# Feeding a hybrid encoder layer transposed, unnormed input, with the norms' roots applied at the outputs

### What does this kernel compute?

```python
# x (1, 512, 2048), mem (1, 256, 2048), float32; 6 forgetting heads, 6 GDN heads, 4 memory heads, 128 wide
def rms_norm(x, gain):
    y = x * lax.rsqrt(jnp.mean(x * x, axis=-1, keepdims=True) + NORM_EPS)
    return y * gain

u = rms_norm(h, norm_mix)
p = u @ w_in                     # q, k, v of every head, forget gates, z, a, beta
fq, fk = rms_norm(fq, fox_q_norm), rms_norm(fk, fox_k_norm)
o_fox = forgetting_attention(fq, fk, fv, log_sigmoid(ff + fox_f_bias))
o_gdn = gated_deltanet(gqkv, gz, ga, gb, ...)     # causal conv, chunked delta rule
mk, mv = jnp.split(rms_norm(mem, mem_norm) @ w_mem_kv, 2, axis=-1)
o_mem = memory_attention(rms_norm(mq, mem_q_norm), rms_norm(mk, mem_k_norm), mv)
h = h + concat(o_fox, o_gdn, o_mem) @ w_out
gate, up = jnp.split(rms_norm(h, norm_ffn) @ w_gate_up, 2, axis=-1)
h = h + (silu(gate) * up) @ w_down
```

### What does the change do?

The host transposes each core's tokens and the memory. The device loads the tokens as eight pieces of 512 KB, one for each unit of group 0, alternating with that group's weights; the slices are split from SBUF with no norm applied. ScalarE squares the raw slices. After group 0, TensorE sums the squares over the partitions: 16 matmuls with a stationary tile of 32 columns of ones, in four column tiles of one bank, and one more matmul over the four partial sums. The reciprocal roots of the tokens multiply the keys and values when they are taken from PSUM (by VectorE, where ScalarE copied the keys), the own queries in ScalarE's copy, and the gates. The memory goes the same way one group later. The second forgetting head moves from group 7 to group 1, ahead of the memory heads. The two halves of the split tokens lie side by side for each slice, so that a 1 MB buffer comes free with every unit of the last group, and the mask is loaded again for each forgetting head.

```diff
-GROUPS = [("fox", 0)] + [("mem", h) for h in range(N_MEM)] + \
-         [("gdn", 0), ("gdn", 1), ("fox", 1), ("fox", 2), ("gdn", 2), ("gdn", 3), ("fox", 3), ("fox", 4), ("fox", 5),
+GROUPS = [("fox", 0), ("fox", 1)] + [("mem", h) for h in range(N_MEM)] + \
+         [("gdn", 0), ("gdn", 1), ("fox", 2), ("fox", 3), ("gdn", 2), ("gdn", 3), ("fox", 4), ("fox", 5),
           ("gdn", 4), ("gdn", 5)]
 N_GROUPS = len(GROUPS)
+MEM_END = 1 + max(n for n, (kind, _) in enumerate(GROUPS) if kind == "mem")
...
-MEM_AT = {11: (0, 1, 2, 3), 12: (4, 5), 13: (6, 7)}
+MEM_SQ_AT = VPG + 1
+MEM_SUMS_AT = VPG + 5
+MEM_AT = {VPG + 6: 0, VPG + 8: 1, VPG + 10: 2, VPG + 12: 3}
...
-EARLY_AT = [40, 46, 52, 60, 68, 93, 97, 101]
+EARLY_AT = [52, 56, 60, 64, 68, 93, 97, 101]
...
-        x_hi = place("x_hi", KD * SEQ, F32R)[:, :].rearrange("p (k t) -> p k t", k=KD)
-        x_lo = place("x_lo", KD * SEQ, F32R)[:, :].rearrange("p (k t) -> p k t", k=KD)
+        x_hl = place("x_hl", 2 * KD * SEQ, F32R)[:, :].rearrange("p (k s t) -> p k s t", k=KD, s=2)
+        x_hi, x_lo = x_hl[:, :, 0], x_hl[:, :, 1]
...
+        x_parts, x_sums, x_col_sums = bank[7], bank[6], bank[5][:, 0:2]
+        mem_parts, mem_sums = bank[7][:, 0:MEM_LEN], bank[7][:, MEM_LEN:2 * MEM_LEN]
...
-        places = {f"big{i}": two(big_raw, i // 2 + RAW_BIG // 2 * (i % 2)) for i in range(RAW_BIG)}
+        places = {f"big{i}": two(big_raw, i) for i in range(RAW_BIG)}
...
-                if place == "own0":
-
-                    sp.wait_ge(unit_done, UPG * (1 + N_MEM))
+                if place in ("extra0", "own0"):
+
+                    sp.wait_ge(unit_done, UPG * MEM_END)
                 if place == "spare":
 
-                    sp.wait_ge(sem("x_turned"), KD)
+                    sp.wait_ge(sem("raw_sums"), 3)
                 if place[:-1] == "big":
 
-                    sp.wait_ge(unit_done, OUT_UNIT0 - UPG + 2 * (int(place[-1]) // 2 + 1))
+                    sp.wait_ge(unit_done, OUT_UNIT0 - UPG + int(place[-1]) + 1)
...
-            x_v = x.rearrange("(t p) c -> p t c", p=P)
-            for t in range(TT):
-                sp.dma_start(tokens[:, t, :], x_v[:, t, :]).then_inc(sem(f"x_in{t}"), 16)
-
+            def load_x(j):
+                sp.dma_start(res_t[:, 1024 * j:1024 * j + 1024], x_t[j]).then_inc(sem(f"x_in{j}"), 16)
+
+            X_AT = {0: (0, 1), 1: (2,), 2: (3, 4), 3: (5, 6), 4: (7,)}
             for b in range(N_PROJ):
                 load(b)
+                for j in X_AT.get(b, ()):
+                    load_x(j)
+                if b == UPG - 1:
+                    sp.dma_start(extra_raw[:, :], mem_t).then_inc(sem(f"x_in{UPG - 1}"), 16)
...
-            def x_transpose(k):
-
-                pe.wait_ge(sem("x_split"), k - 4)
-                for t in range(TT):
-                    last = turn(k, t)
-                last.then_inc(sem("x_turned"), 1)
...
+            def squares_by_quarter(parts, sq, per):
+
+                tiles = 1024 // per
+                for k in range(KD):
+                    q = k % 4
+                    last = mm(parts[32 * q:32 * q + 32, :], K["ones"][:, 0:32], sq[k // tiles][:, per * (k % tiles):per * (k % tiles) + per],
+                              start=(k < 4), stop=(k >= KD - 4))
+                last.then_inc(sem("raw_sums"), 1)
+
+            def input_sums():
+
+                pe.wait_ge(sem("raw_parts"), 1)
+                mm(x_sums, K["ones"], x_root, start=True, stop=True)
+                for rows_, col, t0 in ((slice(0, P), 0, SEQ - P), (slice(0, OWN), 1, OWN0), (slice(OWN, P), 1, OWN0)):
+                    last = mm(x_col_sums[rows_, col:col + 1], x_root[:, t0:SEQ], K["ones"][:, 0:1], start=True, stop=True)
+                last.then_inc(sem("raw_sums"), 1)
+
+            def memory_sums():
+                pe.wait_ge(sem("raw_parts"), 2)
+                mm(mem_sums, K["ones"], mem_root, start=True, stop=True).then_inc(sem("raw_sums"), 1)
+
+            def gates(ks):
 
                 pe.wait_ge(sem("gate_w_split"), 1)
-                pe.wait_ge(sem("x_split"), KD)
-                for k in range(KD):
+                pe.wait_ge(sem("input_split"), KD)
+                for k in ks:
                     w = wg[:, k, 0:WG_LO + NG]
                     mm(bank[3][0:WG_LO + NG, :], w, x_hi[:, k, :], start=(k == 0), stop=False)
                     last = mm(bank[3][0:WG_LO + NG, :], w, x_lo[:, k, :], start=False, stop=(k == KD - 1))
-                last.then_inc(sem("gates_ready"), 1)
+                if ks[-1] == KD - 1:
+                    last.then_inc(sem("gates_ready"), 1)
...
             pe.wait_ge(sem("ident_in"), 16)
-            for t in range(TT):
-                pe.wait_ge(sem("x_normed"), t + 1)
-                for k in range(5):
-                    last = turn(k, t)
-                    if t == TT - 1:
-                        last.then_inc(sem("x_turned"), 1)
             for t in range(OUT_VISIT0):
                 u, half = divmod(t, 2)
-                if half == 0:
-                    for k in (2 * u + 5, 2 * u + 6):
-                        if k < KD:
-                            x_transpose(k)
                 unit_half(u, half)
-                for j in MEM_AT.get(t, ()):
-                    mem_transpose(j)
                 if t == VPG - 1:
-                    gates()
+                    pe.wait_ge(sem("raw_squared"), UPG)
+                    squares_by_quarter(x_parts, x_sq, SEQ)
+                    gates(range(6))
+                    input_sums()
+                    gates(range(6, KD))
+                if t == MEM_SUMS_AT:
+                    pe.wait_ge(sem("raw_squared"), UPG + 4)
+                    squares_by_quarter(mem_parts, mem_sq, MEM_LEN)
+                if t == MEM_SUMS_AT + 1:
+                    memory_sums()
...
-            for t in range(TT):
-                act.wait_ge(sem(f"x_in{t}"), 16)
-                link(fn(scratch[:, :], tokens[:, t, :], ACT.Square, accum_out=ssx[:, t:t + 1]))
-                if t == 0:
-                    act.wait_ge(sem("ident_in"), 16)
-                    act.dma_start(prm[:, :], par).then_inc(sem("par_in"), 16)
-                inv_root(rx[:, t:t + 1], ssx[:, t:t + 1], 1.0 / D_MODEL).then_inc(sem("rx_ready"), 1)
-            hi_half(0)
-            hi_half(1)
...
+            def x_split(j):
+
+                act.wait_ge(sem(f"x_in{j}"), 16)
+                for k in (2 * j, 2 * j + 1):
+                    fn(x_hi[:, k, :], x_raw[:, k, :], ACT.Copy, scale=A["norm_mix"][:, k:k + 1]).then_inc(sem("input_hi"), 1)
+
+            def x_square(j):
+                fn(x_sq[j], res_t[:, 1024 * j:1024 * j + 1024], ACT.Square).then_inc(sem("raw_squared"), 1)
...
+            def input_roots():
+
+                act.wait_ge(sem("raw_sums"), 1)
+                fn(x_root, x_parts, ACT.Copy).then_inc(sem("raw_parts"), 1)
+                act.wait_ge(sem("raw_sums"), 2)
+                act.wait_ge(sem("ident_in"), 16)
+                link(fn(own_root, x_col_sums, ACT.Ln, scale=1.0 / (32 * D_MODEL), bias=eps))
+                fn(own_root, own_root, ACT.Exp, scale=-0.5)
+                inv_root(x_root, x_sums, 1.0 / (32 * D_MODEL)).then_inc(sem("norm_roots"), 1)
+
+            def mem_square(j):
+                if j == 0:
+                    act.wait_ge(sem(f"x_in{UPG - 1}"), 32)
+                fn(mem_sq[j], extra_raw[:, 1024 * j:1024 * j + 1024], ACT.Square).then_inc(sem("raw_squared"), 1)
+
+            def memory_parts():
+                act.wait_ge(sem("raw_sums"), 3)
+                fn(mem_root, mem_parts, ACT.Copy).then_inc(sem("raw_parts"), 1)
+
+            def memory_roots():
+                act.wait_ge(sem("raw_sums"), 4)
+                inv_root(mem_root, mem_sums, 1.0 / (32 * D_MODEL)).then_inc(sem("norm_roots"), 1)
 
             def mem_split(j):
-                act.wait_ge(sem("mem_turned"), j + 1)
-                for k in (2 * j, 2 * j + 1):
-                    fn(um_hi[:, k, :], mem_bank(j)[:, (k % 2) * 256:(k % 2) * 256 + 256], ACT.Copy,
-                       scale=A["mem_norm"][:, k:k + 1]).then_inc(sem("mem_hi_done"), 1)
-
-            def take_k(n, kind, h):
-
-                k_free(act, n)
-                act.wait_ge(sem("k_sums"), n + 1)
-                w = MEM_LEN if kind == "mem" else SEQ
-                dst = cin_k[:, HALO:] if kind == "gdn" else tiles_of(n).k_all[:, 0:w]
-                fn(dst, bank[1][:, 0:w], ACT.Copy).then_inc(sem("bank1_taken"), 1)
+                for k in range(4 * j, 4 * j + 4):
+                    fn(um_hi[:, k, :], mem_raw[:, k, :], ACT.Copy, scale=A["mem_norm"][:, k:k + 1]).then_inc(sem("input_hi"), 1)
...
+                fn(own_tok, bank[0][:, 0:OWN_W], ACT.Copy, scale=own_root[:, col:col + 1]).then_inc(sem("own_copied"), 1)
...
+                    if h > 0:
+                        act.wait_ge(sem("fox_max"), h)
+                    act.dma_start(tl.ncb, mask).then_inc(sem("nc_row_in"), 16)
...
+            def x_split(j):
+
```

(213 more changed lines are left out.)

17 lines of the change are left out of this document (2 added, 15 removed).

### Where does the old version spend its time?

The page is one execution under the profiler, slowest core; times in us unless marked ns, Lnnn a source line. Parts: engine busy times, 40 slices in busy tenths (PEclk is TensorE's granted clock), DMA queues, the critical chain, the costliest instruction groups (busy, mean ns, idle before and its releaser), DMA issues.

```text
span 941.8 us, 12034 instructions; the slowest of 8 cores (936.3 to 941.8 us)
## 1 busy us (share of the span) xinstructions
PE 802.6 (85%) x5044; PEld 508.9 (54%) x5044; DVE 324.8 (34%) x555; ACT 270.6 (29%) x459; POOL 57.0 (6%) x85
## 2 busy tenths in 40 slices
PE   2998899999999999999999888999676666666656
PEld 1778899888777888777776453333111111111111
DVE  3666866468454567353464512000000000000000
ACT  5754557455354355233333201100000000000000
POOL 0320000001110001110100200000000000000000
PEclk9997999999999999999999959999999999999999
DMA  9635578665434341323429999999999999999996
GB/s 285 211 114 146 171 225 258 198 199 174 136 97 139 117 143 46 113 55 114 140 76 307 346 344 325 330 343 349 339 334 345 342 339 340 342 346 333 344 343 228
DMA packets 40966, 223.11 MB, mean 237 GB/s; under 512 B 5467, under 2 KB 5723, under 8 KB 21201
## 3 DMA queue, kind: packets, MB, share of 16 engines
q1 hardware_dynamic: 37760, 216.55, 69.6%
q10 hardware_dynamic: 3153, 5.80, 2.0%
HBM read 221.77 MB, written 0.56 MB: 236 GB/s over the span
## 4 chain that ended last, share of the span: by engine, by line
PE 55%; DMA 34%; DVE 8%; ACT 2%; issue 1%; SPq 0%; ACTq 0%; DVEq 0%
PE psum L624 11%; DMA w_raw<-in_w_down 11%; PE psum L625 9%; PE psum L626 9%; PE psum L637 9%; DMA w_raw<-in_w_gate_up 7%; DMA out_raw<-in_w_gate_up 4%; DMA big_raw<-in_w_gate_up 3%; DMA split_raw<-in_w_gate_up 3%; DMA own_raw<-in_w_down 3%; PE psum L896 2%; DMA tokens<-in_x 2%; PE psum L880 1%; PE psum L643 1%; PE psum L642 1%
## 5 line engine op out<-in xcount | busy, mean ns | idle before, releaser
L624 PE MATMUL psum<-x_hi,w_hi 128*128 128x512 f32 x384 | 160.1, 417 | 0.6 <-ACT work L1092 0.6
L625 PE MATMUL psum<-x_lo,w_hi 128*128 128x512 f32 x384 | 151.0, 393 | 0.0
L1043 ACT ACTIVATE w_hi<-w_raw 128x1024 fp32r<-128x1024 f32 (+1 forms) x128 | 118.0, 923 | 101.2 <-PE psum L643 40.5
L1353 DVE TENSOR_TENSOR w_lo<-w_raw,w_hi 128x1024 fp32r<-128x1024 f32 x88 | 108.0, 1229 | 47.2 <-ACT w_hi L1043 47.1
L1655 DVE TENSOR_TENSOR act_prod<-psum,work 128x256 f32<-128x256 f32 x11 | 4.7, 425 | 321.7 <-ACT work L1333 321.7
L626 PE MATMUL psum<-x_hi,w_lo 128*128 128x512 f32 x224 | 88.4, 394 | 0.0
L1328 ACT ACTIVATE work<-psum,small 128x512 f32<-128x512 f32 x11 | 7.6, 688 | 269.2 <-PE psum L637 269.2
L624 PEld LDWEIGHTS psum<-x_hi,w_hi 128*128 128x128 f32 x384 | 72.7, 189 | 19.5 <-issue 5.2
L625 PEld LDWEIGHTS psum<-x_lo,w_hi 128*128 128x128 f32 x384 | 72.9, 190 | 11.2
L637 PE MATMUL psum<-big_raw,work 128*64 128x512 f32 x232 | 54.7, 601 | 23.2 <-DMA big_raw<-in_w_gate_up 23.2
L626 PE MATMUL psum<-x_hi,w_hi 128*128 128x512 f32 x160 | 62.6, 392 | 0.0
(11 more groups left out here) (297 smaller groups left out, 1132.5 us busy)
## 6 DMA issues: line engine op xcount, KB each, us to landing
w_raw<-in_w_proj SPq DMA_DIRECT2D x108, 512.0 KB, 3.9
big_raw<-in_w_gate_up SPq DMA_DIRECT2D x29, 1024.0 KB, 32.9
big_raw<-in_w_down SPq DMA_DIRECT2D x19, 1024.0 KB, 33.4
tokens<-in_w_gate_up SPq DMA_DIRECT2D x17, 1024.0 KB, 33.4
split_raw<-in_w_gate_up SPq DMA_DIRECT2D x12, 1024.0 KB, 31.1
extra_raw<-in_w_gate_up SPq DMA_DIRECT2D x10, 1024.0 KB, 33.5
big_raw<-in_w_out SPq DMA_DIRECT2D x8, 1024.0 KB, 12.1
w_raw<-in_w_gate_up SPq DMA_DIRECT2D x8, 1024.0 KB, 32.1
```

The costliest lines, as they stand in the source:

```text
L624: mm(dst, ahi, bhi, start=first, stop=False)
L625: mm(dst, ahi, blo, start=False, stop=False)
L1043: fn(split_slots(u)[0], raw_unit(u), ACT.Copy).then_inc(hi_done, 1)
L1353: tt(lo, raw_unit(u), hi.bitcast(F32), ALU.subtract).then_inc(lo_done, 1)
```

### How fast was the old version?

| what | value |
|---|---|
| median of three runs | 945.15 us |
| the profiled execution's own time | 943.61 us |
| its span on the slowest core | 941.8 us (cores 936.3 to 941.8) |
| TensorE busy, share of the span | 802.6 us, 85% |
| VectorE, ScalarE, GpSimd busy | 324.8, 270.6, 57.0 us |
| mean rate of the DMA engines | 237 GB/s |
| chain that ended last | PE 55%, DMA 34%, DVE 8%, ACT 2% |
| loads of 1 MB of w_gate_up and w_down | 31 to 33 us from issue to landing |
| eight transposes of 128 x 128 (L646) on the chain | 0.88 us |
| a matmul with 512 columns, start to start (L624 to L626) | 0.23 us |
| the last gdn pair's result and the last units of the output projection on the chain | 577.81 and 578.22 us |

### Did it help?

New time over old: 0.990, so faster.

The changed kernel takes 935.99 us (median of four, 934.79 to 936.33) where the kernel before takes 945.15: 0.990 of it, 95% interval 0.9888 to 0.9913. That is 9.2 us saved, or 1.0%, where 20 us were forecast.

The account below looks back on a forecast made before the run. TensorE bounds the projections and the weight stream the end. 20.5 us gained at the gates, less about 7 and 2, left 11.5; plus 6 and 2 for buffers, about 20 us saved: 925 us, range 916 to 937.

Parts of the forecast that it names:

- the earlier start: Start of the projections: first product at about 10.5 us instead of 27.4, 17 us sooner.
- The lead at group 1: Behind the gates: 20.5 us gained at the gates, less about 7 us for work that joins them.
- the transposes inside group 0: Group 0: without its transposes, at 0.88 us for eight, some 3.5 us more go.
- Loads: Group 0: its transpose gain holds unless the interleaved loads hold the group up; no size given.
- The tokens' sums and the gates: After group 0: square matmuls 3.7 us, sums 1.4 and some 2 of waiting join the gates, about 7 us.
- The step that failed: Group behind the gates: a 512-column group hides the gates' side work, 6 us of about 7 lost come back.
- the memory's sums: Memory's square sums, one group after the tokens': they cost 2 us.
- The 2 us for buffers freed unit by unit: Last group's weight buffers: releasing them unit by unit gains 2 us.
- a saving ahead of it reaches the end: Weight stream at the end: released by the projections' progress, so time saved ahead reaches the end nearly whole.
- the case held for 0.44: Whole kernel: time within 2% of the kernel before, chance 0.44.
- a gain of the order: Group behind the gates: the 512-column group put there wins back 6 us.
- a cost of the sums: The memory's sums: a cost of 2 us, counted separately from the gain of the order.

Follow-up runs that it names:

- the four variants on the second chip: Changed kernel with all input awaited (ratio 1.0036), without the memory's norm (0.9839), with loads spread (0.9867); kernel before with only the new order of heads (0.9918).
- both profiles: The changed kernel run again as it is (936.33 us, shortest of five), and the changed kernel with buffers released in pairs (ratio 0.9945).

### Why was the prediction right in direction and too large?

The kernel became 9.2 us faster because the projections start 18.45 us sooner. It did not become 20 us faster because the second group of the projections (group 1, the second forgetting head) then loses most of that lead: it takes 12.35 us longer than the same group in the kernel before with only the order of heads changed.

- **The main cause, the earlier start, was forecast rightly.** The prediction let the first product come at 10.5 us, 17 us sooner, because nothing waits for four token tiles to be squared, scaled and turned. It came at 10.1 us in the median, 18.45 us sooner. With ScalarE made to await all input, and the rest of the change kept, the kernel took 1.0036 of the time before instead of 0.990: about 13 us, more than the whole 9.2 us.
- **The lead at group 1 came out nearly as forecast, with luck.** The prediction had 13.5 us there; it is 14.55. It counted 3.5 us for the transposes inside group 0, the first group, but they were worth twice that: with all input awaited, so that no load held the group up, TensorE ran 28 us from its first product to the end of the group, where it ran 35 before (68 transposes at 0.11 us are 7.5 us). Loads then took 4.6 us back, which the prediction had allowed for without pricing: the weight block issued at 7.0 us landed at 26.5, behind token pieces that later units use, and TensorE waited 3.1 us on the slowest core. The Trainium skill ("DMA: Bandwidth & Descriptors", section "Queues, rings and completion order") says that each DMA engine consumes its descriptors in ring order; by that, pieces issued ahead stand in front, and the run agrees: with one piece issued for each block, the median wait fell from 2.85 to 0.45 us and the ratio from 0.990 to 0.9867, 3 us. The tokens' sums and the gates took 5.8 us more than the gates before, where 7 were counted.
- **The step that failed is group 1.** The prediction counted 6 us back there, from idle time and lowered clock that a 512-column group would hide, and only 2 us for the memory's sums. The first half is a real effect: the new order alone, put into the kernel before, removed all of the 4.6 us of idle time and 3.4 us of lost clock in group 1 and made the kernel 7.9 us faster (ratio 0.9918). But the change fills the same group with work that earlier ended in group 0: the memory's squares, sums, roots and splits. TensorE was idle 6.6 us and lost 3.05 us to the clock there, so nothing came back. Against the kernel with the new order alone, which does the same heads in group 1, the lead fell from 14.75 to 2.4 us inside this one group. So everything in the change but the order was worth only some 2 to 3 us in the end (0.990 against 0.9918, with intervals that overlap, and 3.4 us at the end of group 15, the last).
- **The memory's sums were sized by their matmuls alone.** The prediction's 2 us are near the 2.5 us that these matmuls take, but their chain through ScalarE and VectorE adds waits of 2.1 and 2.5 us, and the clock falls behind them. With the memory's norm left out, group 1 was 7.05 us shorter and the ratio 0.9839, 5.8 us. That is over half of the 12.35 us. Of the rest most is TensorE standing idle: 4.1 us of idle time were left in group 1 in that run. Of these 2.2 us are a wait with another cause, 2.1 us in the changed kernel: the keys are now taken by VectorE with a multiplication, where ScalarE copied them, and stand there behind the first head's work. This is read from VectorE's timeline; no run put the copy back.
- **The 2 us for buffers freed unit by unit did not come.** From the end of the last group to the end of the kernel it is 430.0 us before and 429.9 after; on another chip 430.2, and 431.0 with the release in pairs put back, while single cores differ by up to 5 us. The stream of weights moves some 340 GB/s to the end in all of them, so a saving ahead of it reaches the end, as forecast: a lead of 9.75 us at the end of group 15 was 8.45 at the end of the same executions, and 9.2 in the medians of all.
- **The chances and the range.** 935.99 us lies inside 916 to 937 near its edge, in the case held for 0.44. The prediction added a gain of the order to a cost of the sums as if they were independent. They share one group, and what one freed the other filled.

### What carries over to other kernels?

When work is moved off the start, ask which later stage receives it, and draw up that stage's chain engine by engine instead of pricing the moved matmuls: here 2.5 us of matmuls for the memory's sums cost 7 us of their group. A wide matmul group behind a serial stretch hid it fully here, but no longer when a second serial stretch was moved in beside it. And loads issued early through one queue can delay those that are needed first: issuing them in the order of the units that use them gave back 3 us.

### What did the runs show of the hardware beyond what was expected?

- The clock fell to the lower of its two levels (1.2 and 2.4 GHz) behind short gaps. In the kernel before, TensorE was busy 2.74 of 5 us at 75 to 80 us, and the granted clock was 0.51 in the 10 us that followed; with only the order of heads changed it was busy throughout, and the clock stayed at 1.00.
- The changed kernel's profile shows a third level between the two. Windows of its slowest core:

```profile
584.00:598.00 14.00, 14.00 (x58) 4.58 (x56) 0.47 (x3) 2.43 (x4) 0.00 (x0) 0.81 0.99 332
600.00:603.00 3.00, 3.00 (x18) 1.00 (x16) 0.41 (x1) 0.00 (x0) 0.00 (x0) 1.00 1.03 317
605.00:618.00 13.00, 13.00 (x54) 4.16 (x51) 0.42 (x1) 1.07 (x2) 0.00 (x0) 0.81 1.00 340
```

The kernel before had 1.00 in these stretches. The Trainium skill ("TensorE: Matmul & The Clock Gate", section "Seeing it yourself") tells of a peak-current limit that takes a whole die to 13/16 of the clock within about 5 to 20 us of a third core's starting dense matmuls and holds it there while they last. The level agrees, 0.81. The condition does not: from 100 to 500 us TensorE was busy 394 to 396 of 400 us on all eight cores of this chip, at a mean granted clock of 1.00, and 0.81 came in stretches of 5 to 15 us, nearly all of them behind the projections. None of the four variants on the second chip shows the level; on the third both profiles do. It cost nothing that the end shows, as the DMA share is 0.99 to 1.00 there at 332 to 340 GB/s.
- The weight stream differed by chip. The kernel before took 945.15 us on the first and 951.78 on the second, so only ratios compare across them. From the end of group 15 to the end it was 435 to 437 us in the four variants on the second chip and 430 to 431 on the others, with 337 to 339 GB/s from 700 to 900 us against 341 to 344 on the cores read.
